# Last stage of a decoder trunk: residual and one expert's rows added on TensorE, the other's and the root steps on VectorE

### Which function is being tuned?

```python
def _rmsnorm(x, g):
    y = x * lax.rsqrt(jnp.mean(x * x, axis=-1, keepdims=True) + RMS_EPS)
    return y * g
...
x = x + concat([o_a, o_b, o_c]) @ w_out      # attention, x is (1024, 1024) float32
h = _rmsnorm(x, norm_ffn)
# top-1 group, top-2 experts inside it: two experts e with gate weight for each token
x = x + sum over the token's two experts of gate[e] * ((silu(h @ w_gate[e]) * (h @ w_up[e])) @ w_down[e])
return _rmsnorm(x, norm_final)
```

### What does the change do?

- `gfin` has a buffer that the experts' weights leave earlier, and its load is issued when block 29's down product is done, ahead of SyncE's overflow loop.
- VectorE makes eight 128x128 diagonal matrices `dw2` of the second expert's weights in one instruction. TensorE adds into PSUM identity x `x2` and `dw2` x `y2`, as float32, four products of 128x512 a tile, in four pairs of banks. VectorE adds `w1 * y1` to that, one instruction a tile where there were two.
- GpSimd gathers `y2` ahead of `y1`, each with a semaphore of its own.
- The Newton steps run on VectorE, ahead of the scalings of their batch; the batches are 3, 3, 1 and 1 tiles, and the first is scaled behind the add of tile 4, the second behind that of tile 6.

```diff
--- before.py
+++ after.py
@@ -348,7 +348,8 @@
 
         y1 = at("y1", [P, NT, D], f32, ZD)
         y2 = at("y2", [P, NT, D], f32, ZD + 32 * KB)
-        gfin = at("gfin", [P, D], f32, ZB + 56 * KB)
+        gfin = at("gfin", [P, D], f32, ZC)
+        dw2 = at("dw2", [P, NT, P], f32, ZB + 56 * KB)
         junk3 = at("junk3", [P, D], f32, ZB + 60 * KB)
 
         PS = ctx.enter_context(nc.psum_tensor("PS", [P, 8, 512], f32))
@@ -470,6 +471,9 @@
         ovf_y = sem("ovf_y")
 
         k_in = [sem(f"k_in{t}") for t in range(NT)]
+        k_in2 = [sem(f"k_in2_{t}") for t in range(NT)]
+        k_diag = sem("k_diag")
+        k_mm = sem("k_mm")
         k_acc = sem("k_acc")
         k_ss = sem("k_ss")
         k_out = sem("k_out")
@@ -483,7 +487,7 @@
         RS_D, RS_H, RS_K = 4, 5, 13
         ROUTES = ((0, 4, "0"), (4, 6, "1"), (6, 8, "2"))
         A_BATCH = ((0, 1), (1, 1), (2, 2), (4, 4))
-        K_BATCH = ((0, 4), (4, 3), (7, 1))
+        K_BATCH = ((0, 3), (3, 3), (6, 1), (7, 1))
 
         class Events:
 
@@ -706,6 +710,8 @@
                 eid = sp_.value_load(info[0:1, 1 + n - NE:2 + n - NE], min_val=0, max_val=NE - 1)
                 sp_.wait_ge(m_dn, n - RING + 1)
                 load_expert(eid, n % RING)
+            sp_.wait_ge(m_dn, NB - (NB - RING) % RING)
+            sp_.dma_start(gfin[:], a["g_fin"]).then_inc(gfin_in, 16)
             sp_.wait_ge(m_dn, NB)
             n_ovf = sp_.value_load(info[0:1, 0:1], min_val=0, max_val=MAX_OVF - SURE)
             with sp_.Fori(0, MAX_OVF - SURE) as j:
@@ -716,7 +722,6 @@
                     sp_.dma_start(wdn[0][:], a["wdn"][eid].rearrange("p (k n) -> p k n", k=2)).then_inc(ovf_w, 16)
 
             sp_.wait_ge(ovf_y, 16 * n_ovf + 1)
-            sp_.dma_start(gfin[:], a["g_fin"]).then_inc(gfin_in, 16)
             for t in range(NT):
                 sp_.wait_ge(k_out, t + 1)
                 sp_.dma_start(out[t * P:(t + 1) * P, :], y1[:, t, :]).then_inc(k_st, 16)
@@ -862,14 +867,11 @@
             pool.wait_ge(ovf_y, 16 * n_ovf + 1)
             apart(pool)
             for t in range(NT):
-                for k, dst in enumerate((y1, y2)):
+                for k, dst, landed in ((1, y2, k_in2), (0, y1, k_in)):
                     pool.indirect_dma_start(
                         out=dst[:, t, :], out_offset=None, in_=Y_d,
                         in_offset=bass.IndirectOffsetOnAxis(ap=slot[:, k, t:t + 1], axis=0))\
-                        .then_inc(k_in[t], 16)
-            for b, (t, w) in enumerate(K_BATCH):
-                pool.wait_ge(k_ss, t + w)
-                newton(t, w, D, RS_K + b)
+                        .then_inc(landed[t], 16)
 
 
         @block.scalar
@@ -1687,26 +1689,35 @@
                     dve.wait_ge(ovf_pe, 3 * j + 3)
                     V_.tensor_copy(out=YO[0:CAP, 0, 512:D], in_=PS[0:CAP, 6, :]).then_inc(ovf_dve, 1)
 
+            dve.wait_ge(ovf_y, 16 * n_ovf + 1)
+            V_.tensor_tensor(out=dw2[:], in0=ident.unsqueeze(1).broadcast_to([P, NT, P]),
+                             in1=w12[:, 1, :].unsqueeze(2).broadcast_to([P, NT, P]), op=ALU.mult).then_inc(k_diag, 1)
             dve.wait_ge(gfin_in, 16)
-            dve.wait_ge(k_in[0], 32)
+
             def k_final(b):
                 t0, w = K_BATCH[b]
-                dve.wait_ge(rs_done, RS_K + b + 1)
+                y, v, z = (x[:, t0:t0 + w] for x in (rstd, nv, nz))
+                dve.wait_ge(k_ss, t0 + w)
+                chain(V_.tensor_scalar(out=v, in0=ssq[:, t0:t0 + w], scalar1=1.0 / D, scalar2=EPS, op0=ALU.mult,
+                                       op1=ALU.add))
+                dve.wait_ge(rs_guess, RS_K + b + 1)
+                chain(V_.tensor_tensor(out=z, in0=y, in1=y, op=ALU.mult))
+                chain(V_.tensor_tensor(out=z, in0=z, in1=v, op=ALU.mult))
+                chain(V_.tensor_scalar(out=z, in0=z, scalar1=-0.5, scalar2=1.5, op0=ALU.mult, op1=ALU.add))
+                chain(V_.tensor_tensor(out=y, in0=y, in1=z, op=ALU.mult))
                 for t in range(t0, t0 + w):
                     V_.scalar_tensor_tensor(out=y1[:, t, :], in0=x2[:, t, :], scalar=rstd[:, t:t + 1],
                                             in1=gfin[:], op0=ALU.mult, op1=ALU.mult).then_inc(k_out, 1)
 
             for t in range(NT):
-                dve.wait_ge(k_in[t], 32)
-                for k, y in enumerate((y1, y2)):
-                    V_.scalar_tensor_tensor(out=x2[:, t, :], in0=y[:, t, :], scalar=w12[:, k, t:t + 1],
-                                            in1=x2[:, t, :], op0=ALU.mult, op1=ALU.add).then_inc((link, k_acc)[k], 1)
-                    if k == 0:
-                        dve.wait_ge(link, lk.next())
-                if t == 5:
-                    k_final(0)
-            k_final(1)
+                dve.wait_ge(k_in[t], 16)
+                dve.wait_ge(k_mm, t + 1)
+                V_.scalar_tensor_tensor(out=x2[:, t, :], in0=y1[:, t, :], scalar=w12[:, 0, t:t + 1],
+                                        in1=flat(2 * (t % 4)), op0=ALU.mult, op1=ALU.add).then_inc(k_acc, 1)
+                if t in (4, 6):
+                    k_final(t // 2 - 2)
             k_final(2)
+            k_final(3)
 
 
         @block.tensor
@@ -2116,6 +2127,24 @@
                     pe_.wait_ge(ovf_dve, 7 * j + 6)
                     down_product(0, 0).then_inc(ovf_pe, 1)
 
+            def residual(t):
+                for h in range(2):
+                    mm(PS[:, 2 * (t % 4) + h, :], ident, x2[:, t, h * 512:h * 512 + 512], start=True, stop=False)
+
+            pe_.wait_ge(ovf_y, 16 * n_ovf + 1)
+            for t in range(4):
+                residual(t)
+            pe_.wait_ge(k_diag, 1)
+            for t in range(NT):
+                if t >= 4:
+                    pe_.wait_ge(k_acc, t - 3)
+                    residual(t)
+                pe_.wait_ge(k_in2[t], 16)
+                for h in range(2):
+                    ins = mm(PS[:, 2 * (t % 4) + h, :], dw2[:, t, :], y2[:, t, h * 512:h * 512 + 512],
+                             start=False, stop=True)
+                ins.then_inc(k_mm, 1)
+
 
 _WIDTHS = (512, 128, 128, 128, 128, 128, 128, 24, 256, 256, 256, 4, 256, 256, 256)
 _NAMES = ("q", "kc", "vc", "ks", "vs", "kw", "vw", "gate", "fq", "fk", "fv", "ff", "dq", "dk", "dv")
```

### What did one profiled run look like?

How to read it: one execution, slowest core, us unless ns; L and a number is a source line. 1 busy time by engine, 2 the same in 40 slices (tenths; PEclk the granted TensorE clock), 3 DMA queues, 4 the chain that set the end, 5 groups by cost and what they waited for, 6 DMA issues and landing times.

```text
span 1250.9 us, 29576 instructions
## 1 busy us (share of the span) xinstructions
PE 1123.7 (90%) x12090; PEld 911.0 (73%) x12090; DVE 614.2 (49%) x1597; ACT 386.2 (31%) x691; POOL 190.0 (15%) x425
## 2 busy tenths in 40 slices
PE   6999899999898999999989799975999999999920
PEld 5989788777686888888767678865777777776710
DVE  5332245235574777665787333565344334433328
ACT  6411112223353555544766322210111111111103
POOL 1020000001221222221452100011010001000043
PEclk9999899999896999999999899976999999999975
DMA  8022754363465565444543522249899999999556
GB/s 344 17 84 72 238 174 147 116 202 113 109 135 188 120 139 133 113 112 119 155 138 89 195 93 93 81 169 332 305 385 378 396 379 378 388 385 372 211 196 249
DMA packets 69381, 251.58 MB, mean 201 GB/s; under 512 B 22176, under 2 KB 30272, under 8 KB 59392
## 3 DMA queue, kind: packets, MB, share of 16 engines
q1 hardware_dynamic: 59328, 219.53, 52.5%
q0 software_dynamic: 6112, 16.79, 3.9%
q10 hardware_dynamic: 3808, 13.37, 2.8%
HBM read 205.34 MB, written 49.15 MB: 203 GB/s over the span
## 4 chain that ended last, share of the span: by engine, by line
PE 76%; DMA 9%; DVE 7%; issue 3%; SPq 2%; ACT 1%; POOL 1%; POOLq 0%; DVEq 0%; ACTq 0%
PE PS L2067 14%; PE PS L1748 12%; PE PS L1924 10%; PE PS L2075 9%; PE PS L2004 7%; PE PS L1737 5%; PE PS L1863 4%; PE PS L1902 4%; PE PS L1903 3%; DMA k<-T_d 3%; DMA wdn<-in_wdn 2%; PE PS L2058 2%; PE PS L1896 1%; DMA wst<-in_wt 1%; SPq L604 1%
## 5 line engine op out<-in xcount | busy, mean ns | idle before, releaser
L1038 ACT ACTIVATE pt<-PS,cst 128x512 f32<-128x512 f32 (+3 forms) x288 | 172.4, 650 | 141.5 <-PE PS L1903 108.5
L2067 PEld LDWEIGHTS PS<-XT,wgu 128*64 128x64 f32 x4352 | 185.0, 139 | 32.4 <-issue 31.3
L2067 PE MATMUL PS<-XT,wgu 128*64 128x96 f32 x4352 | 191.5, 250 | 6.5 <-issue 5.0
L1345 DVE CUSTOM_DVE_ANT_0 junkm<-PS,cst 128x512 f32<-128x512 f32 (+3 forms) x276 | 136.5, 532 | 74.7 <-PE PS L1863 70.9
L1924 PEld LDWEIGHTS PS<-V,pt 128*64 128x64 f32 x3840 | 130.5, 141 | 39.7 <-issue 23.3
L1924 PE MATMUL PS<-V,pt 128*64 128x65 f32 x3840 | 153.9, 231 | 3.5 <-issue 2.5
L2075 PE MATMUL PS<-wdn,aT 128*96 128x512 f32 x272 | 122.5, 593 | 0.9 <-DVE YO L1659 0.9
L1748 PE MATMUL PS<-hTh,wth 128*128 128x512 f32 x256 | 103.1, 403 | 4.6 <-DVE wtl L1193 4.6
L796 POOL TENSOR_SCALAR_AFFINE_SELECT pt<-pt 128x128 f32<-128x128 f32 x224 | 68.9, 311 | 243.0 <-ACT pt L1038 195.4
L1748 PE MATMUL PS<-hTh,wtl 128*128 128x512 f32 x256 | 100.7, 393 | 0.0
L1748 PE MATMUL PS<-hTl,wth 128*128 128x512 f32 x256 | 100.7, 393 | 0.0
(11 more groups left out here) (265 smaller groups left out, 1619.5 us busy)
## 6 DMA issues: line engine op xcount, KB each, us to landing
wgu<-in_wgu SPq DMA_DIRECT2D x34, 2048.0 KB, 14.5
wdn<-in_wdn SPq DMA_DIRECT2D x34, 1024.0 KB, 20.8
q<-T_d SPq DMA_DIRECT2D x58, 256.0 KB, 4.6
k<-T_d SPq DMA_DIRECT2D x58, 256.0 KB, 5.5
Y_d<-YO ACTq DMA_DIRECT2D x34, 384.0 KB, 10.1
wst<-in_wt SPq DMA_DIRECT2D x16, 512.0 KB, 6.8
T_d<-thi SPq DMA_DIRECT2D x16, 512.0 KB, 2.6
T_d<-tlo SPq DMA_DIRECT2D x16, 512.0 KB, 3.9
```

What stands on the lines that cost most here:

```text
L1038: ins = nc.scalar.activation(pt[:, (n + 2) % 6, 0:nt * P], PS[:, n % 3, 0:nt * P], ACT.Exp, scale=C("slopes", h, h + 1), bias=C("kb", w, w ...
L1345: V_.tensor_tensor_reduce(out=junk_[:, 0:L], in0=PS[:, bank, 0:L], in1=tab, scale=1.0, scalar=-3e38, op0=ALU.add, op1=ALU.max, accum_out=m ...
L2067: ins = mm(PS[h * HD:(h + 1) * HD, 2 + p, f * CAP:(f + 1) * CAP], wgu[q][:, c, lo:lo + HD], XT[:, p, c, :], start=(c == 0 and f == 0), sto ...
```

### How fast was the old version?

| | |
|---|---|
| median of 3 runs | 1250.01 us (1241.28 to 1250.67) |
| profiled execution, its own time | 1252.78 us |
| span in the profile | 1250.9 us |
| mean granted TensorE clock | 0.945 |
| PE busy | 1123.7 us (90%) |
| DVE busy | 614.2 us (49%) |
| ACT busy | 386.2 us (31%) |
| POOL busy | 190.0 us (15%) |

### What was predicted before the run?

The prediction took the gathers to bind the first half, then VectorE's work from tile 4 at 1221 to ready at 1241 (before 1247.8), plus the last store's 3.1 us: about 7 us off 1250, forecast 1243.5 us, range 1236 to 1249.

### What happened to the run time?

The kernel now needs 0.89% more time.

The changed kernel took 1259.93 us (median of 4 runs, 1259.29 to 1261.2), the kernel before 1248.04 in all its runs up to then (4 runs, 1241.28 to 1250.67): ratio 1.0089, interval 1.0054 to 1.0124. The change made it slower by about 0.9%.

What follows compares the result with a forecast made beforehand.

Steps and rivals of the forecast that it cites:

- the norm's factors stop holding VectorE: Behind the last expert product: VectorE's wait until 1215.19 us for the factors goes; with 8 adds removed, 10.3 us.
- eight adds leave VectorE: Last stage: 8 of VectorE's 16 adds of 1284 ns go; together with the factor wait, 10.3 us removed.
- TensorE starts after its skipped loop at about 1208.5: Start of TensorE's last-stage products: about 1208.5 us, if its skipped overflow loop takes as long as SyncE's.
- the price of a product: TensorE's last-stage products: eight were said to take 3.66 us at full clock.
- the gathers had been said to bind: First half of the last stage: sixteen gather issues 1.25 us apart bind; tile 4's land about 1220.5, the last pair about 1228.
- the forecast had the last scaling end at 42.7: End of VectorE's work: tile 7 ready at 1241 us, where before it was 1247.8.
- the guess of 4 to 7 us for the eight residual products: TensorE's first eight residual products, with its clock at 0.52 behind 1199: 4 to 7 us, tile 0 ready near 1215.
- The forecast's way to a slower kernel: TensorE stays at low clock, 32 products take 29 us from 1208.5, total about 1252; slower by over 1% had chance 0.02.

### Why was the prediction wrong?

The main cause of the slower kernel is that the last stage was put behind TensorE, which comes late to it: its first product there starts 19.6 us behind its last expert product, because it first walks through the skipped overflow loop. With that loop left out of TensorE's program and nothing else changed, the last scaling ended 43.8 us behind the last expert product in place of 58.4 (49.5 in the kernel before), and the kernel took 1248.55 us where the one before took 1252.9 (ratio 0.9964, 0.9929 to 0.9999). With the loop, the changed kernel's ratio was 1.0089 (1.0054 to 1.0124).

The forecast was 1243.5 us with a range of 1236 to 1249, against 1259.93 measured. Its steps, in turn:

- That the norm's factors stop holding VectorE was right. VectorE was through its loop and its diagonals 12.4 us behind the last expert product (1208.67 us), and never waited for the factors.
- That eight adds leave VectorE, some 10 us, was right in size: an add from PSUM took 1279 ns, one from SBUF 1284. But VectorE then waited 22.0 us for TensorE.
- The step that failed first was the sentence that TensorE starts after its skipped loop at about 1208.5, "if that takes as long as SyncE's", 10.2 us behind its last product. The rate of one engine was carried over to another. SyncE took about 0.50 us a trip in the kernel before, and VectorE was through in 10.45 us of the changed one. TensorE took 0.75 us a trip, and 3.75 us for the first branch alone. This was to be read before the change was made: in the kernel before, TensorE's branches of that loop run from 1200.2 to 1217.9 us, to 19.6 us behind its last product. Of the 9.4 us (19.6 less 10.2), some 4.7 are the slower trips (19 times 0.25), 3.5 the surplus of the first branch, and 0.7 the wait for VectorE's copy of the last product, behind which TensorE's loop starts and SyncE's does not; half a microsecond is left. With the skipped body of 76 products and transposes cut to one transpose, that first branch took no more than 0.24 us and the first product started 3.5 us earlier (16.0 in place of 19.6); with 10 trips in place of 19 it started 6.3 us earlier (13.3).
- The second step that failed was the price of a product. The row of a down product says x8 for 3.65 us, and it was read as eight products; they are four, each float32 product leaving two records. A product of 128x512 takes 0.86 us at the full clock, so a tile of four costs 3.4 us and 32 cost 27.5; by the price that was read they would be 1.8 and 14.6. This made VectorE wait for every tile, where the gathers had been said to bind. The Trainium skill (FP8 and Floating Point Precision, TensorE Precision Notes) says that true FP32 takes four passes through the array; the trace agrees: 0.86 us at 2.4 GHz are 2,060 cycles, four times 512 columns. With the eight residual pairs left out, 16 products of 32, the last scaling ended at 49.4, 9.0 us earlier than with all.
- The two together fit the miss: the forecast had the last scaling end at 42.7 (1241 less 1198.3), it ended at 58.4. How much of the 15.7 us belongs to each depends on the order in which they are taken. With half the products left out, TensorE had about the work that the price read gave to all 32 (13.8 us, worked out as 16 times 0.86, against 14.6), and the end was still 6.7 us late (49.4); the other half then cost 9.0. With the loop left out and all products at their real price, the end was only 1.1 us late (43.8). So the price did little harm behind a start at 0.8, and much behind the late one. From first product to last scaling it was 38.3 to 39.3 us in the three traces that had the loop and all products, so a start at 10.2 would have ended near 49, level with the kernel before; this is an estimate, as no run started there. By it 9.4 us are the start and 6.3 the price.
- The clock was a small term, and the guess of 4 to 7 us for the eight residual products carried the second error too. They took 9.54 us, 4.7 of them at a granted clock of 0.50, behind the idle stretch; without the idle stretch they took 7.11. So the low clock cost 2.4 us there. The forecast's way to a slower kernel was TensorE at the low clock throughout; the kernel became slower with TensorE at the full clock from 1220.5 us on.
- The gain was there in the rest of the change. With TensorE's part undone and the earlier factors, the roots on VectorE, the batches and the gathers' order kept, the last scaling ended at 46.2, 3.3 us ahead of the kernel before, and the kernel took 1249.02 us against 1252.9 (ratio 0.9947, 0.9901 to 0.9993). TensorE's part turned that gain into a loss of 8.9: 12.2 us in all.

The 3.5 us that the first branch takes beyond the others fit code that had to be brought in. In that branch the trace has a transfer of 0.02 MB on an instruction queue, as in all five traces with the full body, and with the short body there is neither a long branch nor a transfer before 19.7 us. The Trainium skill (Runtime: NRT & Kernel Launch, Instruction fetch mechanics) says that a taken branch whose target is not among the loaded pages waits for a fetch. The traces agree, though they do not name the engine that the transfer was for. What stays open is why a branch of TensorE's loop takes 0.21 us where one of SyncE's takes 0.05.

### What carries over to other kernels?

Before work is moved to an engine that looks idle, find when that engine's program reaches it: skipped loops and branches are not in the busy shares, and their time is read from the rows of that engine's own branches, in the trace of the kernel before, not from another engine's. Count what a row's x means against the code (here two records a float32 product) before a duration is divided by it. Work that depends on nothing late, like the residual here, can stand ahead of such a stretch; behind it, it pushes the rest. No run here moved it there: with the loop left out, the residual products started 0.8 us behind the last expert product and were done before the diagonals were.

### What did the runs show of the hardware?

- A skipped loop of 19 trips held TensorE for 18.84 us and VectorE for 10.45 us in the same kernel; ten trips held TensorE for 12.56 us.
- Skipping a body of 76 products and transposes took TensorE 3.75 to 4.12 us the first time and 0.21 to 0.22 by the median; skipping a body of one transpose never took more than 0.24.
- Eight float32 products of 128x512 took 7.11 us when they followed the expert products at once, 9.54 behind 19.6 us of idle time, and 8.94 (granted clock 0.81) behind 4.5 us of it.
- VectorE's instruction with one operand in PSUM was as fast as with all in SBUF (1279 ns against 1284).
- GpSimd's gather issues took up to 1.75 us in the kernel before and up to 1.42 us with TensorE's part undone, while VectorE added from SBUF; in the changed kernel, where VectorE stood still for most of that time, at most 0.96 us. Shortest, median and longest were 937, 941 and 1747 ns in the kernel before; the changed kernel's, from the view of line L871:

```profile
L871 POOL DMA_INDIRECT y<-Y_d,slot x16: 933/937/962, 1201.1 to 1219.7; - x16
...
DMA to landing us min/median/max: 5.4/6.3/6.5
```

- The last expert product ended anywhere from 1192.9 to 1199.4 us in the seven traces, though the code ahead of it is the same but for one load. This drift of 6.5 us is not much smaller than what the change does, and is why distances inside a trace, and not the spans, were compared.
